# A hybrid decoder layer on eight cores: ten units of x turned by DMA, weights asked for later, a start, a look-ahead and a bank edit

## The chip, the cores and the metric

The kernel runs on the 8 cores of one Trainium2 chip. Every core runs the same program on its own eighth of the tokens. The metric is the device time of the slowest core, in microseconds (us).

## The reference

The reference is one layer of a decoder with two branches that share one input projection:

```python
xn = _rms_norm(h, norm_w)
p = jnp.einsum('ntd,de->nte', xn, w_in)
q, k, v, z_a, b, c, hc, z_b, g_a, g_b = jnp.split(p, _split_points(), axis=-1)
q = _rope(_rms_norm(q...), pos); k = _rope(_rms_norm(k...), pos)
o_a = attend(q, k, v, sinks)                      # window of 128 keys, sinks
u = jnp.where(valid, c * hc, 0)
o_b = b * _causal_conv(concat(prefix, u), conv_w)  # width 3
br_a = (o_a * silu(z_a)) @ w_proj_a
br_b = (o_b * silu(z_b)) @ w_proj_b
mixed = sigmoid(g_a) * br_a + sigmoid(g_b) * br_b
return h + mixed @ w_out, k, v, u_ext
```

There are 16384 prompt tokens (with 16 meta tokens ahead) and 128 samples of 8 tokens; the model width is 1024. Outputs are y, and the new windows of keys, values and convolution inputs.

## The kernel before

**Tiling.** A core has 18 units of 128 tokens: 16 of the prompt, the unit SAMPLE and the unit HALO (the 128 prompt tokens ahead of its own). x is read as [128 tokens, 1024], normed, and turned into `xnT`, [128 channels, 8 channel blocks, tokens], bf16, which is what every matmul of the input projection reads. Five column tiles cover the tokens: t = 1 to 4 of 512 columns, and the small tile t = 0 with SAMPLE and four columns of edges (130 or 132 columns).

**The x stage.** Units come in the order `XU` (0 to 11, SAMPLE, HALO, 12 to 15); index i below is the place in it, so that i = 12 is SAMPLE, 13 is HALO and 14 to 17 are the prompt units 12 to 15. For each i: SP loads `xbuf` (six buffers, L566); "N": ScalarE squares it with a sum (`square_x`, L900) and GpSimd takes the root (`root_x`, L1441, L1444); "Y": VectorE writes the normed `xnb` (four buffers, `norm_x`, L1069); "X": TensorE transposes it in 8 matmuls against the identity (L708) and ScalarE copies the result out of PSUM into `xnT` (L913). SP's first 16 loads are in the list `FIRST`; "C" is VectorE's cast of the first 8 weight blocks (L1236).

**The convolution branch.** Items k are pairs (j, t) of a channel block and a column tile; for each, four groups of 8 matmuls (ty 0 to 3: c, h, z_b, b), named `("B", k, ty)` in the plan (L734), or piecewise `("U", ...)` where a tile is begun before all its units are there (L717). ScalarE evicts c (L930), takes the gate (L946) and the first tap (L957); VectorE forms u = c*h (`make_u`, L1175), the taps (L1110, L1117), `times_b` (L1136) and the product into `obT` (`gate_conv`, L1153). Each of the four groups goes into the PSUM bank that `conv_bank` names, and `wait_conv` waits for the reader of what stood there. j = 0 and 1 (items 0 to 9, `K_PRE`) are done while x still comes.

**The later stages.** From item 10 on, the q/k/v projection ("Q", L753) alternates with the convolution; it uses the banks 2 to 5. `("L", "wq0")` and the like are GpSimd's loads of its weights (L1430), cast on the way. SP turns q and k by DMA (L624). Tile (7,0) is item `K_Q`, the first after the q/k/v stage. Then come attention, merge and output projection.

**What sets the order.** `make_plan` writes out one list of events by hand and by a few rates; every engine walks the same list and issues its own share of each event in that order. Semaphores say when. SP's issues of the x stage stand ahead of its walk of the list.

## Time and profile before

| | |
|---|---|
| median of 3 runs | 782.6 us (782.0 to 784.21) |
| the profiled execution | 782.73 us |
| its span, slowest core (5) | 781.5 us |
| spans of the 8 cores | 776.8 to 781.5 us |
| PE busy | 745.0 us, 95% |
| VectorE, ScalarE busy | 484.9 us, 376.5 us |
| HBM | 137 GB/s over the span |

The span runs from the first to the last instruction of a core; the device time has some 1.2 us around it. Engines are PE (TensorE), PEld (its weight loads), DVE (VectorE), ACT (ScalarE), POOL (GpSimd) and SP (SyncE, which only issues DMA here). In the rows, the number in brackets is the idle time of the engine just ahead, with what ended it.

### The profile page before, as it was taken

The numbers are of one execution on the slowest core, as the hardware profiler recorded it, in microseconds if no ns is written. First come the engines' busy times: TensorE is split into PE (matmuls) and PEld (weight loads), VectorE is DVE, ScalarE is ACT, GpSimd is POOL, SyncE is SP. The second block draws the span as 40 slices with busy tenths as digits, with TensorE's granted clock in tenths as the row PEclk, the third lists the DMA queues.
The fourth block names the chain that finished last, engine by engine and source line by source line (L and its number), as shares of the span: only waits on it lengthen the run. The fifth ranks groups of instructions, "written<-read, shape, count | busy, mean of one in ns | idle before, by whom it ended". The sixth has DMA issues, their size and how long they took to land.

```text
span 781.5 us, 15919 instructions; the slowest of 8 cores (776.8 to 781.5 us)
## 1 busy us (share of the span) xinstructions
PE 745.0 (95%) x5060; PEld 393.9 (50%) x5060; DVE 484.9 (62%) x821; ACT 376.5 (48%) x911; POOL 89.7 (11%) x184
## 2 busy tenths in 40 slices
PE   1978999999999999899999999999999999999998
PEld 1756654444444444356555666665544444444443
DVE  2666677888888978755788577767532332333443
ACT  2666464468988888855555545545211111111000
POOL 1132234010101001100000111112111111100000
PEclk9999999999999999999999999999999999999999
...
GB/s 253 322 141 187 52 86 31 34 148 52 107 57 115 96 60 107 102 123 9 49 42 68 76 76 75 83 76 79 132 55 55 55 73 204 101 1 44 334 281 148
DMA packets 72625, 81.83 MB, mean 105 GB/s; under 512 B 47520, under 2 KB 48288, under 8 KB 71904
## 3 DMA queue, kind: packets, MB, share of 16 engines
...
q1 hardware_dynamic: 55872, 47.63, 23.3%
...
q14 instruction: 38, 0.31, 0.1%
HBM read 93.78 MB, written 13.51 MB: 137 GB/s over the span
## 4 chain that ended last, share of the span: by engine, by line
PE 81%; DVE 5%; issue 5%; ACT 5%; DMA 2%; POOL 0%; DVEq 0%; ACTq 0%; SPq 0%; POOLq 0%
PE p_pair L871 28%; PE p_pair L734 20%; PE p_pair L753 10%; PE p_pair L888 8%; PE p_pair L796 7%; PE p_pair L777 2%; PE p_pair L836 2%; PE p_pair L826 2%; PE p_pair L717 1%; ACT s_qb L1013 1%; DMA s_oT<-s_onb 1%; DVE s_xnb L1069 1%; DMA s_idf<-ident 1%; PE p_pair L708 1%; ACT s_xsq L900 1%
## 5 line engine op out<-in xcount | busy, mean ns | idle before, releaser
L734 PE MATMUL p_pair<-s_xnT,s_ring 128*128 128x512 bf16 (+2 forms) x1152 | 225.2, 346 | 6.3 <-DVE s_gbuf L1127 3.3
L734 PEld LDWEIGHTS p_pair<-s_xnT,s_ring 128*128 128x128 bf16 x1152 | 102.0, 97 | 112.9 <-issue 11.8
L871 PE MATMUL p_pair<-s_xnT,s_ring 128*128 128x512 bf16 x512 | 121.0, 378 | 0.0
L753 PE MATMUL p_pair<-s_wqkv,s_xnT 128*128 128x512 bf16 x416 | 98.0, 379 | 0.0
L1034 ACT ACTIVATE s_PT<-p_pair 128x1024 bf16<-128x1024 f32 x66 | 67.6, 1024 | 53.1 <-PE p_pair L777 52.0
L871 PEld LDWEIGHTS p_pair<-s_xnT,s_ring 128*128 128x128 bf16 x512 | 49.2, 97 | 57.5 <-issue 0.5
L796 PE MATMUL p_pair<-s_xnT,s_wza 128*128 128x256 bf16 (+1 forms) x576 | 70.7, 267 | 1.0 <-DVE s_za L1208 1.0
L1422 POOL DMA_DIRECT2D s_ring<-w_g x64 | 33.9, 539 | 318.0 <-PE p_pair L836 118.8
L1013 ACT ACTIVATE s_qb<-s_qr,s_rq 128x64 bf16<-128x64 f32 x272 | 68.7, 335 | 0.3 <-ACT s_rq L1005 0.3
L753 PEld LDWEIGHTS p_pair<-s_wqkv,s_xnT 128*128 128x128 bf16 x416 | 40.2, 97 | 47.4
L1223 DVE SCALAR_TENSOR_TENSOR s_sgb<-s_sgb,p_pair 128x512 f32<-128x512 f32 x32 | 21.9, 685 | 63.0 <-PE p_pair L871 63.0
L871 PE MATMUL p_pair<-s_qT,s_ring 128*128 128x512 bf16 x256 | 60.4, 379 | 0.0
L871 PE MATMUL p_pair<-s_obT,s_ring 128*128 128x512 bf16 x256 | 60.4, 379 | 0.0
L796 PEld LDWEIGHTS p_pair<-s_xnT,s_wza 128*128 128x128 bf16 x576 | 48.5, 97 | 20.5 <-issue 15.2
L1061 ACT ACTIVATE s_sgb<-p_pair 128x512 f32<-128x512 f32 x32 | 19.1, 598 | 78.0 <-PE p_pair L871 78.0
L888 PE MATMUL p_pair<-s_wo,s_mix 128*128 128x512 bf16 x256 | 55.4, 379 | 0.0
L1058 ACT ACTIVATE s_sga<-p_pair 128x512 f32<-128x512 f32 x32 | 19.1, 597 | 74.5 <-PE p_pair L871 74.5
L1216 DVE SCALAR_TENSOR_TENSOR s_sga<-s_sga,p_pair 128x512 f32<-128x512 f32 x32 | 21.9, 684 | 43.3 <-PE p_pair L871 43.3
L986 ACT ACTIVATE s_sq<-p_pair 128x512 f32<-128x512 f32 (+1 forms) x52 | 26.9, 518 | 37.9 <-PE p_pair L753 37.8
L1405 DVE SCALAR_TENSOR_TENSOR s_xo<-p_pair,s_xo 128x512 f32<-128x512 f32 x34 | 23.5, 691 | 34.4 <-PE p_pair L888 34.4
L1318 DVE TENSOR_TENSOR s_tCS<-p_pair,s_rot 128x1024 f32<-128x1024 f32 x34 | 41.3, 1216 | 0.0
L888 PEld LDWEIGHTS p_pair<-s_wo,s_mix 128*128 128x128 bf16 x256 | 25.0, 98 | 30.2
...
## 6 DMA issues: line engine op xcount, KB each, us to landing
...
s_xbuf<-xin SPq DMA_DIRECT2D x18, 512.0 KB, 8.0
s_xo<-xin SPq DMA_DIRECT2D x17, 512.0 KB, 9.8
...
s_wst<-w_b SPq DMA_DIRECT2D x8, 512.0 KB, 8.0
s_wqkv<-w_qkv POOLq DMA_DIRECT2D x6, 512.0 KB, 10.4
...
```

What stands on the lines that cost most here:

```text
L734: ins = e.matmul(o, lhsT=ring[ch % RING][:, kk, :], rhs=xnT[:, kk, c0:c0 + width], start=(kk == 0), stop=(kk == 7))
L753: ins = e.matmul(bank(Q_BANK[t % 4]), lhsT=xnT[:, k, xcol(u)], rhs=wqkv[w % 2][:, k, :], start=(k == 0), stop=(k == 7))
L796: ins = e.matmul(bank(ZA_BANK[f % 2])[:, j * w:(j + 1) * w], lhsT=wza[j0 + j][:, k, :], rhs=xnT[:, k, c0:c0 + w], start=(k == 0), stop=(k ...
L871: ins = e.matmul(merge_bank(*ev), lhsT=ring[ch % RING][:, k, :], rhs=(xnT, qT, xnT, obT)[ty][:, k, c0:c0 + 512], start=(k == 0), stop=(k = ...
L888: ins = e.matmul(bank(n % 8), lhsT=mix_of(u)[:, k, :], rhs=wo[:, k, h * 512:(h + 1) * 512], start=(k == 0), stop=(k == 7))
L986: e.activation(out=sq[n % 2][:, 0:w], in_=acc[:, 0:w], func=AF.Square).then_inc(s_sq, 1)
L1013: ins = e.activation(out=qb[n % NQB][:, h * 64:(h + 1) * 64], in_=qr[n % 3][:, h * 64:(h + 1) * 64], func=AF.Copy, scale=rq[n % 2][:, h:h ...
L1034: ins = e.activation(out=p, in_=SC[:], func=AF.Exp, scale=0.125)
L1216: e.scalar_tensor_tensor(out=sga[m % 2][:], in0=sga[m % 2][:], scalar=1.0, in1=merge_bank("M", m, 1), op0=ALU.add, op1=ALU.mult).then_inc( ...
L1318: e.tensor_tensor(out=products(n).rearrange("p t (h d) -> p t h d", d=64), in0=heads(bank(Q_BANK[n % 4]), nh).unsqueeze(1).broadcast_to([1 ...
L1405: e.scalar_tensor_tensor(out=xv, in0=bank(n % 8), scalar=0.5, in1=xv, op0=ALU.mult, op1=ALU.add).then_inc(s_ya, 1)
L1422: e.dma_start(out=ring[ch % RING][:].rearrange("p k n -> p (k n)"), in_=src).then_inc(d_ring[ch % RING], 16)
```

## The change

1. Ten units of x (i from 8 on, `NXT` = 8) are no longer transposed by TensorE and evicted by ScalarE. SP issues two DMA transposes for each (512 channels each), between its loads of x. Each xnb buffer has a semaphore `d_xt`, and TensorE waits for the units that it reads (`wait_unit`). VectorE's norm of unit i waits for the turning of unit i - 4 from i = 12 on.
2. `xnT` moves so that each unit's columns begin at an aligned address; HALO gets columns of its own 16 behind EDGE, and ScalarE copies the two edge columns from them (event "E", ahead of the small tile's first group, that waits for `s_edge` of 2).
3. The norm look-ahead grows by one: three units ahead for "N", two for "Y".
4. The identity is loaded ahead of the norm weights, and cast behind the first square. Loads of `FIRST` wait for an entry no earlier than the norm weights.
5. The first q/k/v weights are asked for after 16 norms and behind the last root, the second ones after all norms, at Q 1 in the list.
6. Item `K_Q`, the small tile (7,0), uses the banks 6, 7, 0, 1 in place of 6, 5, 6, 5, with the waits moved to match.

```diff
-NXB, NXN, NWS = 6, 4, 5
+NXB, NXN, NWS, NXT = 6, 4, 5, 8
...
-FIRST = [("x", 0), ("nw", 0), ("id", 0), ("w", 0), ("x", 1), ("w", 1), ("x", 2), ("w", 2), ("x", 3), ("w", 3), ("x", 4), ("w", 4),
+FIRST = [("x", 0), ("id", 0), ("nw", 0), ("w", 0), ("x", 1), ("w", 1), ("x", 2), ("w", 2), ("x", 3), ("w", 3), ("x", 4), ("w", 4),
...
     def next_x(i):
 
-        add("X", i)
+        if i < NXT:
+            add("X", i)
+        if i + 3 < NX:
+            add("N", i + 3)
         if i + 2 < NX:
-            add("N", i + 2)
-        if i + 1 < NX:
-            add("Y", i + 1)
-        if i in (9, 13):
-            add("L", "wq%d" % (i // 4 - 2))
+            add("Y", i + 2)
+        if i == 15:
+            add("L", "wq0")
...
     k = ITEM[1, 1]
     for e in whole(k):
-        if e == 1:
+        conv(k, e)
+        if e == 0:
             plan += [("C", 6)]
+        elif e == 1:
+            plan += [("X", 5), ("N", 6), ("C", 7)]
         elif e == 2:
-            plan += [("C", 7)]
-        conv(k, e)
-        if e == 1:
-            plan += [("X", 5)]
-    plan += [("N", 6), ("Y", 6), ("N", 7)]
+            plan += [("Y", 6), ("N", 7)]
+    plan += [("Y", 7)]
     for e in range(3):
         add("F", k, e)
+    plan += [("N", 8)]
...
     k = ITEM[0, 0]
+    plan.append(("E", HALO))
...
-            if t == NX:
+            if t == 1:
+                add("L", "wq1")
...
-            return (6, 7, 0, 1)[e] if k < K_Q else (6, 5, 6, 5)[e]
+            return (6, 7, 0, 1)[e] if k <= K_Q else (6, 5, 6, 5)[e]
...
-        xnT = sb("xnT", -32, [128, 8, TOK + 2], BF16)
+        xnT = sb("xnT", -256, [128, 8, TOK + 16], BF16)
...
-            return slice(EDGE + 2, EDGE + 130) if u == HALO else ucol(u)
+            return slice(EDGE + 16, EDGE + 144) if u == HALO else ucol(u)
...
+        def wait_unit(e, i):
+
+            if i < NXT:
+                e.wait_ge(s_xev, i + 1)
+            else:
+                e.wait_ge(d_xt[i % NXN], 32 * ((i - NXT) // NXN + 1))
...
-                    wait_first(*FIRST[0 if n == 4 else n - 5])
+                    wait_first(*FIRST[0 if n == 4 else max(n - 5, 2)])
...
-            for i in range(10, NX):
-                load_x(i)
+            def turn_x(i):
+
+                e.wait_ge(s_xn, i + 1)
+                for h in range(2):
+                    e.dma_start_transpose(out=xnT[:, 4 * h:4 * h + 4, xcol(XU[i])],
+                                          in_=xnb[i % NXN][:, 512 * h:512 * h + 512]).then_inc(d_xt[i % NXN], 16)
+
+            for i in range(10, NX + NXB):
+                if i - NXB >= NXT:
+                    turn_x(i - NXB)
+                if i < NX:
+                    load_x(i)
...
-                elif k == K_Q and ty == 1:
+                elif k == K_Q + 1 and ty == 0:
+                    e.wait_ge(s_cev, K_Q + 1)
+                elif k == K_Q + 1 and ty == 1:
                     e.wait_ge(s_rp, NQ)
                     e.wait_ge(s_ssum, NQ)
                 elif k > K_Q and ty < 2:
                     e.wait_ge((s_g, s_y3)[ty], k)
-                elif k >= K_Q and ty >= 2:
+                elif k > K_Q and ty >= 2:
...
-                    e.wait_ge(s_xev, XI[q + n - 1] + 1)
+                    for u in range(q, q + n):
+                        wait_unit(e, XI[u])
...
-                        e.wait_ge(s_edge, 1)
+                        e.wait_ge(s_edge, 2)
...
-                            e.wait_ge(s_u, K_Q)
+                            e.wait_ge(s_u, K_Q + 1)
...
-            e.wait_ge(d_id, 16)
-            e.copy(out=ident[:], in_=idf[:]).then_inc(s_id, 1)
             for ev in plan:
                 if ev[0] == "N":
                     square_x(ev[1])
+                    if ev[1] == 0:
+                        e.wait_ge(d_id, 16)
+                        e.copy(out=ident[:], in_=idf[:]).then_inc(s_id, 1)
+                elif ev[0] == "E":
+                    wait_unit(e, XI[HALO])
+                    e.copy(out=xnT[:, :, EDGE + 2:EDGE + 4], in_=xnT[:, :, EDGE + 16:EDGE + 18]).then_inc(s_edge, 1)
...
-                if i >= NXN:
+                if i >= NXN + NXT:
+                    e.wait_ge(d_xt[i % NXN], 32 * ((i - NXN - NXT) // NXN + 1))
+                elif i >= NXN:
                     e.wait_ge(s_xtr, i - NXN + 1)
...
-                    e.wait_ge(s_xn, (10, 14)[i])
+                    e.wait_ge(s_xn, (16, NX)[i])
```

In the rows of the instruction order below, `s_xbuf_83` to `_88` are the six x buffers, `s_xnb_89` to `_92` the four normed ones, `s_ring_79` to `_82` four weight blocks.

**ScalarE, from the gate of tile (1,2) to the c eviction of the small tile (0,0), before.** L900 is a square, L913 an eviction of turned x, L946 a gate, L957 a first tap, L926 and L930 the small tile.

```order
L946 ACTIVATE s_gbuf<-p_pair 128x512 [waits s_zb_mm]
L957 ACTIVATE s_ybuf<-s_ubuf_105,s_convw 128x512 [waits s_u_done]
L913 COPY s_xnT<-p_pair 128x8x128 [waits s_x_turned]
L900 ACTIVATE s_xsq_94,s_ssx_55<-s_xbuf_84 128x1024 [waits s_x1_full,s_x_squared,s_x_rinv]
L913 COPY s_xnT<-p_pair 128x8x128 [waits s_x_turned]
L900 ACTIVATE s_xsq_93,s_ssx_56<-s_xbuf_85 128x1024 [waits s_x2_full,s_x_squared,s_x_rinv]
L913 COPY s_xnT<-p_pair 128x8x128 [waits s_x_turned]
L900 ACTIVATE s_xsq_94,s_ssx_57<-s_xbuf_86 128x1024 [waits s_x3_full,s_x_squared,s_x_rinv]
L930 COPY s_cbuf<-p_pair 128x512 [waits s_u_done,s_c_mm]
L942 COPY s_ubuf_107<-s_ubuf_105 128x2 [waits s_ob_done,s_tap0]
L946 ACTIVATE s_gbuf<-p_pair 128x512 [waits s_zb_mm]
L957 ACTIVATE s_ybuf<-s_ubuf_106,s_convw 128x512 [waits s_u_done]
L926 COPY s_us_108<-s_stT 128x16x2 [waits s_state_full]
L930 COPY s_cbuf<-p_pair 128x132 [waits s_u_done,s_c_mm]
```

**The same stretch, changed.** L927 is a square, L977 a gate, L988 a first tap, L939 the new edge copy.

```order
L977 ACTIVATE s_gbuf<-p_pair 128x512 [waits s_zb_mm]
L988 ACTIVATE s_ybuf<-s_ubuf_105,s_convw 128x512 [waits s_u_done]
L927 ACTIVATE s_xsq_93,s_ssx_56<-s_xbuf_85 128x1024 [waits s_x2_full,s_x_squared,s_x_rinv]
L927 ACTIVATE s_xsq_94,s_ssx_57<-s_xbuf_86 128x1024 [waits s_x3_full,s_x_squared,s_x_rinv]
L927 ACTIVATE s_xsq_93,s_ssx_54<-s_xbuf_87 128x1024 [waits s_x4_full,s_x_squared,s_x_rinv]
L961 COPY s_cbuf<-p_pair 128x512 [waits s_u_done,s_c_mm]
L973 COPY s_ubuf_107<-s_ubuf_105 128x2 [waits s_ob_done,s_tap0]
L977 ACTIVATE s_gbuf<-p_pair 128x512 [waits s_zb_mm]
L988 ACTIVATE s_ybuf<-s_ubuf_106,s_convw 128x512 [waits s_u_done]
L939 COPY s_xnT<-s_xnT 128x8x2 [waits s_xn1_turned]
L957 COPY s_us_108<-s_stT 128x16x2 [waits s_state_full]
L961 COPY s_cbuf<-p_pair 128x132 [waits s_u_done,s_c_mm]
```

The three evictions are gone, and the squares are those of one unit later. The edge copy stands behind the first tap of tile (0,3), which waits for VectorE's product (`s_u_done`); it waits itself for the turning of HALO.

**VectorE on the same stretch, changed.** From `gate_conv` of tile (1,2) (L1186); L1102 is a norm, L1208 a product u, L1143 a tap.

```order
L1186 TENSOR_TENSOR s_obT<-s_ybuf,s_gbuf 128x512 [waits s_conv_b,s_zb_gate]
L1102 SCALAR_TENSOR_TENSOR s_xnb_91<-s_xbuf_85,s_rsx_60,s_nwb 128x1024 [waits s_x_rinv,s_xn2_turned]
L1102 SCALAR_TENSOR_TENSOR s_xnb_92<-s_xbuf_86,s_rsx_61,s_nwb 128x1024 [waits s_x_rinv,s_xn3_turned]
L1208 TENSOR_TENSOR s_ubuf_106<-s_cbuf,p_pair 128x512 [waits s_c_evicted,s_h_mm,s_tap0]
L1143 SCALAR_TENSOR_TENSOR s_ybuf<-s_ubuf_106,s_convw,s_ybuf 128x512 [waits s_tap2,s_carried]
```

Two norms stand between `gate_conv` and the product u of tile (0,3); they now wait for a turning by DMA (`s_xn2_turned`, `s_xn3_turned`).

**SP behind its first loads of x, before.** L566 is a load of x, L602 the rotary table.

```order
L566 DMA s_xbuf_87<-xin 128x1024 [waits s_x_normed]
L566 DMA s_xbuf_88<-xin 128x1024 [waits s_x_normed]
L602 DMA s_rot<-rot 128x2304
L607 DMA s_wqk<-q_norm_w 128x64
L607 DMA s_wqk<-k_norm_w 128x64
```

**The same, changed, from unit 14 on.** L579 is a load of x, L617 a turning, L625 the rotary table.

```order
L579 DMA s_xbuf_87<-xin 128x1024 [waits s_x_normed]
L617 DMA_TRANSPOSE s_xnT<-s_xnb_92 128x4x128 [waits s_x_normed]
L617 DMA_TRANSPOSE s_xnT<-s_xnb_92 128x4x128
L579 DMA s_xbuf_88<-xin 128x1024 [waits s_x_normed]
L617 DMA_TRANSPOSE s_xnT<-s_xnb_89 128x4x128 [waits s_x_normed]
L617 DMA_TRANSPOSE s_xnT<-s_xnb_89 128x4x128
L617 DMA_TRANSPOSE s_xnT<-s_xnb_90 128x4x128 [waits s_x_normed]
L617 DMA_TRANSPOSE s_xnT<-s_xnb_90 128x4x128
L617 DMA_TRANSPOSE s_xnT<-s_xnb_91 128x4x128 [waits s_x_normed]
L617 DMA_TRANSPOSE s_xnT<-s_xnb_91 128x4x128
L617 DMA_TRANSPOSE s_xnT<-s_xnb_92 128x4x128 [waits s_x_normed]
L617 DMA_TRANSPOSE s_xnT<-s_xnb_92 128x4x128
L617 DMA_TRANSPOSE s_xnT<-s_xnb_89 128x4x128 [waits s_x_normed]
L617 DMA_TRANSPOSE s_xnT<-s_xnb_89 128x4x128
L617 DMA_TRANSPOSE s_xnT<-s_xnb_90 128x4x128 [waits s_x_normed]
L617 DMA_TRANSPOSE s_xnT<-s_xnb_90 128x4x128
L625 DMA s_rot<-rot 128x2304
L630 DMA s_wqk<-q_norm_w 128x64
L630 DMA s_wqk<-k_norm_w 128x64
```

Each load is preceded by the two turnings of one unit; twelve turnings follow the last load, and the rotary table and the constants stand behind all of them.

**TensorE at tile (7,0) and the first group of (7,1), before.**

```order
L734 MATMUL p_pair<-s_xnT,s_ring_79 128x132 [waits s_ring4_full,s_c_evicted]
L734 MATMUL p_pair<-s_xnT,s_ring_79 128x132 x7
L734 MATMUL p_pair<-s_xnT,s_ring_80 128x132 [waits s_ring5_full,s_rope_products,s_q_ssum]
L734 MATMUL p_pair<-s_xnT,s_ring_80 128x132 x7
L734 MATMUL p_pair<-s_xnT,s_ring_81 128x130 [waits s_ring6_full,s_c_evicted]
L734 MATMUL p_pair<-s_xnT,s_ring_81 128x130 x7
L734 MATMUL p_pair<-s_xnT,s_ring_82 128x130 [waits s_ring7_full,s_u_done]
L734 MATMUL p_pair<-s_xnT,s_ring_82 128x130 x7
L734 MATMUL p_pair<-s_xnT,s_ring_79 128x512 [waits s_zb_gate]
```

**The same, changed.**

```order
L761 MATMUL p_pair<-s_xnT,s_ring_79 128x132 [waits s_ring4_full,s_c_evicted]
L761 MATMUL p_pair<-s_xnT,s_ring_79 128x132 x7
L761 MATMUL p_pair<-s_xnT,s_ring_80 128x132 [waits s_ring5_full,s_u_done]
L761 MATMUL p_pair<-s_xnT,s_ring_80 128x132 x7
L761 MATMUL p_pair<-s_xnT,s_ring_81 128x130 [waits s_ring6_full,s_zb_gate]
L761 MATMUL p_pair<-s_xnT,s_ring_81 128x130 x7
L761 MATMUL p_pair<-s_xnT,s_ring_82 128x130 [waits s_ring7_full,s_conv_b]
L761 MATMUL p_pair<-s_xnT,s_ring_82 128x130 x7
L761 MATMUL p_pair<-s_xnT,s_ring_79 128x512 [waits s_c_evicted]
```

The third and fourth group no longer wait for the first two to be read out (`s_c_evicted`, `s_u_done`) but for the readers of the tile before; tile (7,1) begins when c is evicted, and not when the gate is done.

## Rows read from the trace of the kernel before

**Rows 1.** The page, busy time of each engine over the span

```profile
PE 745.0 (95%) x5060; PEld 393.9 (50%) x5060; DVE 484.9 (62%) x821; ACT 376.5 (48%) x911; POOL 89.7 (11%) x184
```

**Rows 2.** Spans and mean granted clock of two cores

```profile
core 5: 781.5 us, clock 0.995
core 6: 780.1 us, clock 1.000
```

**Rows 3.** Start: landings after issue; ScalarE and TensorE in order of time

```profile
s_xbuf<-xin SPq DMA_DIRECT2D x1, 512.0 KB, 4.1
...
s_idf<-ident SPq DMA_DIRECT2D x1, 64.0 KB, 7.4
...
9.49 0.30 ACT L905 CAST s_ident<-s_idf 128x128 bf16<-128x128 f32 x1 [7.15 <-DMA s_idf<-ident]
...
13.47 1.01 PE L708 MATMUL p_pair<-s_ident,s_xnb 128*128 128x128 bf16 x8 [13.47 <-DVE s_xnb L1069]
...
34.11 3.61 PE L734 MATMUL p_pair<-s_xnT,s_ring 128*128 128x512 bf16 x16 [0.39 <-DVE s_ring L1236]
```

**Rows 4.** Groups by line, 30 to 90 us: busy, mean ns, idle before, releaser

```profile
L717 PE MATMUL p_pair<-s_xnT,s_ring 128*128 128x128 bf16 (+1 forms) x234 | 20.3, 242 | 0.7 <-ACT s_xnT L913 0.7
L1069 DVE SCALAR_TENSOR_TENSOR s_xnb<-s_xbuf,s_rsx,s_nwb 128x1024 bf16<-128x1024 f32 x13 | 16.7, 1282 | 7.8 <-POOL s_rsx L1444 6.9 <-PE p_pair L708 0.9
...
L900 ACT ACTIVATE s_xsq<-s_xbuf 128x1024 bf16<-128x1024 f32 x12 | 12.7, 1060 | 0.0
L708 PE MATMUL p_pair<-s_ident,s_xnb 128*128 128x128 bf16 x104 | 8.1, 222 | 7.2 <-DVE s_xnb L1069 7.2
...
L900 ACT ACTIVATION_READ_ACCUMULATOR s_xsq<-s_xbuf 128x1 f32 x12 | 2.3, 194 | 0.0
...
L1117 DVE SCALAR_TENSOR_TENSOR s_ybuf<-s_ubuf,s_convw,s_ybuf 128x512 f32<-128x512 f32 (+1 forms) x6 | 4.5, 748 | 0.3
```

**Rows 5.** TensorE in order of time, and the clock of 75 to 90

```profile
65.49 3.66 PE L717 MATMUL p_pair<-s_xnT,s_ring 128*128 128x256 bf16 x32
...
72.98 1.89 PE L734 MATMUL p_pair<-s_xnT,s_ring 128*128 128x512 bf16 x8
77.14 0.61 PE L708 MATMUL p_pair<-s_ident,s_xnb 128*128 128x128 bf16 x8 [2.27 <-DVE s_xnb L1069]
77.58 3.39 PE L734 MATMUL p_pair<-s_xnT,s_ring 128*128 128x512 bf16 x8
...
99.78 1.89 PE L753 MATMUL p_pair<-s_wqkv,s_xnT 128*128 128x512 bf16 x8
...
75.00:90.00 15.00, 12.87 (x114) 9.35 (x115) 10.09 (x23) 8.52 (x18) 1.48 (x4) 0.89 0.27 53
```

**Rows 6.** SP's turnings of q, and of keys beside weight loads (155 to 165)

```profile
L624 SPq DMA_TRANSPOSE s_qT<-s_qb x34: 1180/1185/9742, 175.5 to 332.5; - x34
DMA to landing us min/median/max: 2.4/2.5/23.3
...
s_KT<-s_qb SPq DMA_TRANSPOSE x3, 10.4
```

**Rows 7.** DMA issues: an x load alone, then loads of 56 to 58

```profile
s_xbuf<-xin SPq DMA_DIRECT2D x1, 512.0 KB, 3.8
...
s_rot<-rot SPq DMA_DIRECT2D x1, 1152.0 KB, 15.2
s_xbuf<-xin SPq DMA_DIRECT2D x1, 512.0 KB, 10.9
...
s_wqkv<-w_qkv POOLq DMA_DIRECT2D x2, 512.0 KB, 12.9
```

**Rows 8.** TensorE at tile (7,0), in order of time

```profile
343.28 1.08 PE L734 MATMUL p_pair<-s_xnT,s_ring 128*128 128x132 bf16 x16
344.68 1.14 PE L734 MATMUL p_pair<-s_xnT,s_ring 128*128 128x130 bf16 x16 [0.31 <-ACT s_cbuf L930]
347.45 3.56 PE L734 MATMUL p_pair<-s_xnT,s_ring 128*128 128x512 bf16 x8 [1.64 <-DVE s_gbuf L1129]
```

More of the change, by code:

```diff
@@ L342, in build_program @@
     ncs_d = dout("nc_s", [128, 256])
-    BASE = 16544
-    R1 = 145600
+    BASE = 16768
+    R1 = 145504
     R2 = R1 + 13696
@@ L456, in build_program @@
         wo = sb("wo", R2 + 32896, [128, 8, 1024], BF16)
-        xo = [sb("xo%d" % i, 110592 + 4096 * i, [128, D]) for i in range(4)]
+        xo = [sb("xo%d" % i, 110496 + 4096 * i, [128, D]) for i in range(4)]
         xo += [sb("xo%d" % (i + 4), 4096 * i, [128, D]) for i in range(9)]
@@ L464, in build_program @@
         d_st, s_id = sem("state_full"), sem("id_cast")
+        d_xt = [sem("xn%d_turned" % i) for i in range(NXN)]
         d_ws, s_wc = [sem("wst%d_full" % i) for i in range(NWS)], sem("w_cast")
```

24 lines of the change are left out of this document (13 added, 11 removed).

## The prediction

> **What bounds the kernel now.** I read the page's busy shares first, then the spans of the cores, the waits around the first 100 us, and the rows of the few places that the diff touches. TensorE is busy for 95% of the span [rows 1], so a change pays only where it removes TensorE work or TensorE waits. The cores end at different times [rows 2]: core 5 is slowest at 781.5, but core 6, whose granted clock is 1.000, ends at 780.1, and core 5 has a clock of 0.995. The time is that of the slowest core, so both have to be followed. The profiled execution took 782.73 us, 1.2 more than its span, and stands 0.1 above the median of 782.6; I add 1.2 to every span.
>
> TensorE first works at 13.47 [rows 3]. From 30 to 90 it waits 7.2 us ahead of its turning groups (normed x late) and 0.7 for the eviction of turned x [rows 4]; each group of 8 holds it from 77.14 to 77.58, 0.44 us [rows 5]. One wait, before 77.14, is followed by 8 matmuls that take 3.39 us in place of 1.89 as at 72.98: the granted clock is at its 1.2 GHz level there (0.89 in the mean of 75 to 90) [rows 5]. That cost core 5 some 1.7 us; core 6 lost nothing to the clock. From 99.78 (the first q/k/v matmul) TensorE has next to no waits until the banks of tile (7,0) [rows 8], so what is won before 99.78 stays won.
>
> **The sum, part by part.**
>
> *Identity first.* ScalarE stands until 9.49 for the identity, though x 0 landed 4.1 us after it was asked for, and squares x 0 only then [rows 3]. With the square first and the identity ahead of the norm weights, the norm waits for those weights, that land at the latest when the identity does now, 7.4 after its issue [rows 3]. The first turning then comes near 10, 3 us earlier. But x 1 and the block weights still come at the rate of the loads. Walking the order on with the durations of rows 4 gives 2.8 earlier at x 1, 2.4 at x 3, 1.9 at x 5, and at the third 512-column group of tile (1,1), which waits for a cast of weights at 34.11 [rows 3], 1.5. Bounds: 0 (weights set everything) to 3. I take **-1.5**.
>
> *Ten units without TensorE.* 80 matmuls go: 10 x 0.44 = **-4.4**. Ten evictions of about 1 us go from ScalarE, which gives no time by itself.
>
> *Waits that go.* The 7.2 and 0.7 [rows 4] go. A bracket also hides some 0.16 per wait, as busy spans overlap (72.98 plus 8 x 0.216 is 74.71, 2.43 before 77.14, where the row says 2.27 [rows 5]); for seven waits 1.1. Together **-9.0**. The clock loss of 1.7 on core 5 goes with its gap.
>
> *Waits that come.* I walked ScalarE and VectorE forward in the new order, with 1.06 + 0.19 for a square, 1.28 for a norm and 0.75 for a tap [rows 4], and SP with 1.18 for each of the 20 issues, some 2.7 per unit with the load of x in between. A half lands 2.5 after its issue [rows 6], plus up to 2 where an x load (3.8 alone [rows 7]) is ahead on the same queue.
> - Units 6 and 7 are still turned by TensorE and wait for their evictions: 0.5 + 0.35.
> - Units 10 and 11: TensorE, which had them at 65.49 [rows 5], asks for them near 55.5; SP reaches unit 11 at 50.5 and its halves land near 56. 0.6.
> - The edge copy. The new ScalarE instruction stands behind three squares and the ybuf tap of tile (0,3). The tap needs the product u, which on VectorE stands behind two norms. By the walk the two norms end at 61, u at 61.8, the tap at 62.5, the edge near 62.7. TensorE is done with its four 256-column pairs by 59.6. Some 3.0 us of a wait which the kernel before did not have. Bounds: 0 (edge in time) to 5.
> - Tile (0,4) starts on banks whose times_b of tile (1,3) is late by 1.1, since VectorE's two last norms are in between.
> - Unit 17. GpSimd now asks for the first q/k/v weights right after the last root, and SP turns unit 17 some 2 us behind that. A load of x issued 1.3 us behind that same weight load took 10.9 us in place of 3.8, and the weights 12.9 [rows 7]; turnings of keys beside the third weight load took 10.4 in place of 2.5 [rows 6]. So unit 17 lands near 81, and TensorE asks for it near 78.5. I take 2.5; bounds 0 and 6.
> Together **+8.1**.
>
> *q/k/v weights and tables later.* Asked near 70 with a landing of 12.9, the weights are there at 83, before the first q/k/v group at about 91. The rotary table is issued behind the last turning, near 75; at 15.2 [rows 7] it lands by 90. Nothing, but with little cover: past 91 VectorE's first table product is late, its conv products stand behind it, and TensorE with them, one for one. Second weights: asked near 91, first used 60 us later; nothing.
>
> *Banks of tile (7,0).* The four groups of 130 columns run on four banks and not on two. The waits of 0.31 and 1.64 [rows 8] go; the groups' length, 4 x 0.44 from 343.28, would have let the next tile start at 345.05 and not 347.45. Between 1.95 and 2.4; **-2.2**. On core 5 the 8 matmuls at 347.45 also take 3.56, the lower clock again, 1.7 more.
>
> Sum without clock: -1.5 - 4.4 - 9.0 + 8.1 - 2.2 = -9.0. Core 6: 780.1 - 9.0 = 771.1. Core 5: 781.5 - 9.0 - 3.4 = 769.1. The slowest is core 6, and with 1.2 around it the time is **772.3**.
>
> **A page against the row.** The rows say that a turning beside a weight load takes 10.4 and not 2.5 [rows 6], as if it stood behind it. The Trainium skill, "DMA: Bandwidth & Descriptors", section on queues, rings and completion order, says that each DMA engine goes round the queues that have work, packet by packet. By that rule unit 17, whose data is small, would take about twice its time alone, 5 us as an estimate, and land ahead of need; the sum would be 2.5 less, 769.8. I go by the row.
>
> **Rivals.**
> - *Unit 17 is not held up.* If the two queues share evenly, it lands twice as late as alone, 2 x 2.5 = 5 instead of 10.4; any landing under 8 is in time. No wait, 2.5 less: **769.8**; with a shorter edge wait down to 768. For it: a turning holds little of the queue, and unit 17's first half may be through before the weights flow. Against it: the 10.4 and 10.9 [rows 6, 7]. Chance 0.25.
> - *The clock falls in the edge wait.* On core 5 a gap of 2.27 was followed by 3.4 us at the low level, while core 6 kept 2.4 GHz all along [rows 2]. If the new 3.0 us gap does this on the slowest core: +1.7, **774.0**. Chance 0.15.
> - *Turning becomes the bound.* If a half beside x loads takes 5 to 8 us and not 2.5 to 4.5, each of the two places that ask for units just turned (10/11 and the edge) is later by some 2.5: **777**. Chance 0.12.
> - *The bank waits only move,* or the start gives nothing because weights set it: 2.2 or 1.5 back, **774.5**. The second tile's own banks could be the next wait. Chance 0.05.
> - *Slower.* Four xnb buffers: the norm of unit 13 waits for the turning of 9, that of 17 for the turning of 13. With landing L, unit 17 is there at about 43 + 3 x (L + 1.6). Before, TensorE took unit 17 at about 89 (99.78 less 0.4, 6.9 and 3.5 of matmuls behind it, at 0.216 for each of 512 columns), and the bank edit gives 2.2, so the change loses as soon as unit 17 comes past 91: **L over 14.4**. The largest landing of a turning in the trace is 23.3 [rows 6], beside several weight loads; that would give 118, 27 past 91, and a time near **809**; 16 us gives 96 and **787**. Against it: from 42 to 70 the new order has no weight load in flight. Chance 0.03.
>
> **How the numbers follow.** The forecast, 770.5 to 774, has 0.40. The range takes in the rivals but the last and the far end of the turning-bound one: 767.5 to 778.5. About 0.3% (2.3 us) is what a measurement of this kernel can tell from no change. Faster by more than that means under 780.3: all cases but the last and a piece of the turning-bound one, 0.93. Within: 0.04, slower: 0.03.
>
> **What would show it.** Eight turning groups on TensorE, not 18; first TensorE work near 10; the first q/k/v matmul near 91 (core 5), where 99.78 stood; a TensorE wait released by the edge copy of about 3 us near 60; a wait for a DMA of unit 16 or 17 near 79; none of the two waits at (7,0), and no half-clock stretch near 345. Wrong would be: a turning in the x stage that lands in over 5 us (the third rival), a wait of VectorE's norm for a turning, a rotary table that lands past the first q/k/v group, or an edge in time, which would make it near 769.

## The result and the profile after

The changed kernel takes **780.4 us** (median of 9 runs, 779.1 to 781.3), the kernel before 782.7 in the same comparison: a ratio of 0.9966, 95% interval 0.9956 to 0.9976. That is 2.3 us faster where the prediction said 10 (772.3, range 767.5 to 778.5). The sign was right, the size was not.

Spans of the changed kernel, with the mean granted clock:

```profile
core 4: 770.2 us, clock 0.997
core 5: 778.4 us, clock 0.993
core 6: 776.5 us, clock 0.991
core 7: 779.7 us, clock 0.993
```

Core 7 is now the slowest, and no core of this execution has 1.000 any more [rows 2]. In the first 100 us, two of eight cores showed a stretch at the 1.2 GHz level before (0 and 5); now all eight do, and seven of them twice. The page's busy line, and its group of TensorE's column pieces (the helper's line 743):

```profile
PE 741.4 (95%) x4980; PEld 393.4 (50%) x4980; DVE 485.3 (62%) x821; ACT 367.5 (47%) x902; POOL 97.3 (12%) x184
...
L743 PE MATMUL p_pair<-s_xnT,s_ring 128*128 128x128 bf16 (+1 forms) x384 | 37.2, 262 | 15.4 <-DMA s_xnT<-s_xnb 8.6
```

The 80 matmuls and ten evictions are gone [rows 1]: the change does what it says. But 8.6 us of waits for DMA-turned units have come. TensorE of core 7 in order of time, and then core 2 at the waits for unit 11 and for the edge copy:

```profile
10.90 1.01 PE L733 MATMUL p_pair<-s_ident,s_xnb 128*128 128x128 bf16 x8 [10.90 <-DVE s_xnb L1102]
...
15.77 1.01 PE L743 MATMUL p_pair<-s_xnT,s_ring 128*128 128x128 bf16 x8 [1.60 <-DVE s_ring L1269]
...
34.63 3.61 PE L761 MATMUL p_pair<-s_xnT,s_ring 128*128 128x512 bf16 x16 [0.66 <-DVE s_ring L1269]
...
54.24 3.65 PE L743 MATMUL p_pair<-s_xnT,s_ring 128*128 128x256 bf16 x32
60.62 5.32 PE L743 MATMUL p_pair<-s_xnT,s_ring 128*128 128x256 bf16 x32 [2.72 <-DMA s_xnT<-s_xnb]
66.60 10.72 PE L761 MATMUL p_pair<-s_xnT,s_ring 128*128 128x132 bf16 x96 [0.67 <-ACT s_xnT L939]
...
79.77 2.78 PE L743 MATMUL p_pair<-s_xnT,s_ring 128*128 128x256 bf16 x24 [1.57 <-DVE s_ybuf L1169]
88.44 5.63 PE L743 MATMUL p_pair<-s_xnT,s_ring 128*128 128x256 bf16 x32 [5.89 <-DMA s_xnT<-s_xnb]
...
101.28 1.89 PE L780 MATMUL p_pair<-s_wqkv,s_xnT 128*128 128x512 bf16 x8
```

```profile
60.79 3.65 PE L743 MATMUL p_pair<-s_xnT,s_ring 128*128 128x256 bf16 x32 [2.93 <-DMA s_xnT<-s_xnb]
66.55 12.35 PE L761 MATMUL p_pair<-s_xnT,s_ring 128*128 128x132 bf16 x96 [2.10 <-ACT s_xnT L939]
```

Three things are to be seen. The turning begins 2.6 us earlier than on core 5 before (10.90 for 13.47), but the third 512-column group of tile (1,1) starts at 34.63, where it started at 34.11 [rows 3]. These are two different cores; in the mean of the eight the turning begins at 10.1 where it began at 12.3, and that group at 33.1 where it began at 33.5. Two waits for a DMA, 2.72 for unit 11 and 5.89 for unit 17, are each followed by 32 matmuls that take 5.32 and 5.63 in place of 3.65 as at 54.24: the clock. And the first q/k/v matmul stands at 101.28, not at the forecast 91. Over the eight cores it stands between 92.6 and 101.4, before between 97.4 and 100.4. Core 2 kept its clock behind the first wait and lost it behind the second, shorter one: its 96 matmuls take 12.35, where core 7 has 10.72. Core 4 fell only once. The windows of the two stretches of core 7 (columns: span, then busy and count of PE, PEld, DVE, ACT, POOL, then the granted clock, DMA share, GB/s):

```profile
60.60:66.00 5.40, 5.32 (x32) 3.91 (x32) 3.33 (x4) 1.93 (x6) 2.54 (x2) 0.68 1.15 155
...
88.40:94.00 5.60, 5.56 (x33) 4.19 (x34) 0.69 (x1) 1.29 (x3) 1.31 (x3) 0.63 0.66 195
```

VectorE's norm of index 8 on core 7, then SP's queue in order of time, with GpSimd's load of the first q/k/v weights and the rotary table, and then the time from issue to landing of SP's turnings from 43 to 50 and from 74 to 80:

```profile
43.78 1.28 DVE L1102 SCALAR_TENSOR_TENSOR s_xnb<-s_xbuf,s_rsx,s_nwb 128x1024 bf16<-128x1024 f32 x1
...
45.13 2.56 SPq L617 DMA_TRANSPOSE s_xnT<-s_xnb  x2
47.79 1.10 SPq L579 DMA_DIRECT2D s_xbuf<-xin  x1
48.99 2.46 SPq L617 DMA_TRANSPOSE s_xnT<-s_xnb  x2
51.55 0.52 SPq L579 DMA_DIRECT2D s_xbuf<-xin  x1
52.16 2.45 SPq L617 DMA_TRANSPOSE s_xnT<-s_xnb  x2
...
55.34 2.47 SPq L617 DMA_TRANSPOSE s_xnT<-s_xnb  x2
...
73.72 1.29 POOL L1463 DMA_DIRECT2D s_wqkv<-w_qkv  x2
...
82.29 0.56 SPq L625 DMA_DIRECT2D s_rot<-rot  x1
```

```profile
DMA to landing us min/median/max: 3.5/4.5/4.6
...
DMA to landing us min/median/max: 2.6/10.7/12.2
```

SP's first turning waits for its norm, which ends at 45.06. From there a unit costs SP 3.2 us (48.99, 52.16, 55.34), and unit 11, reached at 55.34 and not at 50.5, lands near 60.5. The first half of unit 16 lands in 2.6 us; its second half and both of unit 17, turned beside the weights asked for at 73.72, land 10 to 12 us behind their issue. On the eight cores the halves beside the weights take 6.9 to 12.2.

What went as forecast lies behind 101 us: none of the two waits at tile (7,0) [rows 8] is left, nor the half-clock stretch there.

```profile
342.95 1.95 PE L823 MATMUL p_pair<-s_xnT,s_wza 128*128 128x128 bf16 x32
344.74 3.72 PE L761 MATMUL p_pair<-s_xnT,s_ring 128*128 128x132 bf16 x40
348.29 1.95 PE L823 MATMUL p_pair<-s_xnT,s_wza 128*128 128x128 bf16 x32
```

From the first q/k/v matmul to the first attention matmul it is 254.1 us (254.5 on core 4), where a core with no clock loss there had 256.5.

### The profile page after: what moved, and what is told of

It reads as the page before. It is cut to its first block, busy times and chain, and to the rows that moved or that the text cites. A ratio compares the mean times of both kernels' runs of the same rounds, so it can differ in the third digit from the quotient of the medians.

```text
span 779.7 us, 15781 instructions; the slowest of 8 cores (770.2 to 779.7 us)
## 1 busy us (share of the span) xinstructions
PE 741.4 (95%) x4980; PEld 393.4 (50%) x4980; DVE 485.3 (62%) x821; ACT 367.5 (47%) x902; POOL 97.3 (12%) x184
## 4 chain that ended last, share of the span: by engine, by line
PE 82%; DMA 5%; DVE 4%; issue 3%; ACT 3%; SPq 2%; DVEq 0%; POOL 0%; ACTq 0%; POOLq 0%
PE p_pair L898 28%; PE p_pair L761 20%; PE p_pair L780 10%; PE p_pair L915 8%; PE p_pair L823 7%; PE p_pair L804 2%; PE p_pair L743 2%; PE p_pair L863 2%; DMA s_xnT<-s_xnb 2%; SPq L617 2%; PE p_pair L853 2%; DMA s_oT<-s_onb 1%; ACT s_qb L1044 1%; DMA s_wst<-w_b 1%; DMA s_nwb<-norm_w 1%
## 5 line engine op out<-in xcount | busy, mean ns | idle before, releaser
L761 PE MATMUL p_pair<-s_xnT,s_ring 128*128 128x512 bf16 (+2 forms) x1152 | 220.6, 344 | 5.2 <-DVE s_gbuf L1160 3.2
L761 PEld LDWEIGHTS p_pair<-s_xnT,s_ring 128*128 128x128 bf16 x1152 | 102.4, 98 | 110.2 <-issue 7.6
L898 PEld LDWEIGHTS p_pair<-s_xnT,s_ring 128*128 128x128 bf16 x512 | 49.6, 98 | 57.1 <-issue 0.5
L898 PE MATMUL p_pair<-s_qT,s_ring 128*128 128x512 bf16 x256 | 60.5, 379 | 0.0
L898 PE MATMUL p_pair<-s_obT,s_ring 128*128 128x512 bf16 x256 | 60.5, 379 | 0.0
L743 PE MATMUL p_pair<-s_xnT,s_ring 128*128 128x128 bf16 (+1 forms) x384 | 37.2, 262 | 15.4 <-DMA s_xnT<-s_xnb 8.6
L743 PEld LDWEIGHTS p_pair<-s_xnT,s_ring 128*128 128x128 bf16 x384 | 31.0, 109 | 21.1 <-issue 17.6
```

Source lines behind the costliest of these rows:

```text
L743: ins = e.matmul(bank(conv_bank(k, ty))[:, c0:c0 + 128 * n], lhsT=ring[ty][:, kk, :], rhs=xnT[:, kk, q * 128:(q + n) * 128], start=(kk == ...
L761: ins = e.matmul(o, lhsT=ring[ch % RING][:, kk, :], rhs=xnT[:, kk, c0:c0 + width], start=(kk == 0), stop=(kk == 7))
L898: ins = e.matmul(merge_bank(*ev), lhsT=ring[ch % RING][:, k, :], rhs=(xnT, qT, xnT, obT)[ty][:, k, c0:c0 + 512], start=(k == 0), stop=(k = ...
```

## The experiments

All are compared with the kernel before on the same chip (782.5 to 783.9).

**1. The bank edit alone**, on the kernel before, with the waits of that tile moved as in the change (not shown here).

```diff
-            return (6, 7, 0, 1)[e] if k < K_Q else (6, 5, 6, 5)[e]
+            return (6, 7, 0, 1)[e] if k <= K_Q else (6, 5, 6, 5)[e]
```

> The kernel before with the bank edit alone (tile (7,0) on four banks). Theory: the edit works as forecast, on every core, and adds to the rest: the two waits at (7,0) go, from the first q/k/v matmul to the first attention matmul 254.1 us in place of 256.5, and the time falls by 2.4, to 780.3. Then everything ahead of the first q/k/v matmul gave nothing in the changed kernel. Rival (the waits only move, to the second tile's banks): the same 256.5 and no change of the time.

780.9, ratio 0.9964 (0.9951 to 0.9978), and 254.1 to 254.2 between those two matmuls on seven cores (core 5, with a wait of 3.05 for a DMA ahead of the last of them, has 257.3). The bank edit by itself is worth as much as the whole change. All the rest together, on which some 7 us of the forecast rested, came to nothing.

**2, 3. Units 8 to 11, then all units, by TensorE again.**

```diff
-NXB, NXN, NWS, NXT = 6, 4, 5, 8
+NXB, NXN, NWS, NXT = 6, 4, 5, 12
```

(18 in the third.)

> The changed kernel with six units turned by DMA and not ten: units 8 to 11 are turned by TensorE again. Theory (SP takes 3.2 us per unit and a half lands 4 us behind its issue, so units 10 and 11 come late, and the clock falls behind that wait): the wait of 2.7 to 3.7 us near 60 goes on all cores and with it the half-clock stretch behind it (1.7 us, core 6 more); 4 x 0.44 = 1.8 us of turning come back. First q/k/v matmul some 3 us earlier, time 777 to 778. Rival (norms set the pace; the DMA is only what shows last): the wait takes the name of the norm or of an eviction, and the time stays at 780.4 or rises to 782 by the turning.

> The changed kernel with no unit turned by DMA: look-ahead, identity first, late q/k/v weights, the edge copy and the banks stay, TensorE turns all 18 units and ScalarE evicts them. Theory (the turnings by DMA and the clock behind their waits ate the gain): the waits for turned units, 2.7 to 3.7 and 4 to 5.9 us, and the half-clock stretches go, 4.4 us of TensorE work come back: 773 to 776. Rival (ten evictions of about 1 us are what made norms late in the kernel before): waits for the norm come back, some 4 to 7 us of them, and the time is 778 to 782.

The second missed: 781.4 (0.9982). The wait for units 10 and 11 did go, but the next took its place. The edge copy was now late by 3.0 to 3.1 on every core, the clock fell there, and unit 17 was as late as ever (1.6 to 6.1). ScalarE has four evictions more here; that they add to the wait is not shown, as the ninth run, without them, has 2.1 to 3.1. Core 2:

```profile
67.59 12.38 PE L761 MATMUL p_pair<-s_xnT,s_ring 128*128 128x132 bf16 x96 [3.01 <-ACT s_xnT L939]
...
90.74 6.19 PE L743 MATMUL p_pair<-s_xnT,s_ring 128*128 128x256 bf16 x32 [6.09 <-DMA s_xnT<-s_xnb]
```

The third came as the theory had it: **774.7** (0.9888, 0.9874 to 0.9903), though TensorE turns ten units more. Neither waits for norms nor a second half-clock stretch came back; a wait of 2.8 for the edge copy is left, and the first q/k/v matmul stands at 92.0 to 95.9. So the old waits go without any turning by DMA, and the turning by DMA gives back what that is worth. That it is the look-ahead that takes them away (with the order of events in tile (1,1) that comes with it) follows by elimination, as the first, sixth and seventh runs each take out another part; it was not run by itself.

**4. The first q/k/v weights behind unit 17's turning.**

```diff
+                elif i == 0:
+                    e.wait_ge(d_xt[(NX - 1) % NXN], 32 * ((NX - 1 - NXT) // NXN + 1))
                 else:
-                    e.wait_ge(s_xn, (16, NX)[i])
+                    e.wait_ge(s_xn, NX)
```

> The changed kernel with the first q/k/v weights asked for only when unit 17 has been turned. Theory (these weights, asked for at 73.7, hold up the turnings of units 16 and 17, that land 10 to 12 us behind their issue): the halves land in 3 to 5 us, the wait near 88 of 4 to 5.9 us goes on the slow cores, and the second half-clock stretch with it; the weights land near 90, ahead of their first use. First q/k/v matmul at 95 to 97, time 774 to 776. Rival (turnings are late by SP's own queue, with or without the weights): unit 17 lands past 86 all the same, and the time stays within 1 us of 780.4.

784.3 (1.0013), slower; the expectation missed in time and was right in its mechanism. No core waits for unit 17, and on core 6 its turnings land in 2.4 to 4.0 us. But GpSimd stands 6.9 us for them, the block weights behind come beside the q/k/v weights and the rotary table, and TensorE waits for those, 1.2 to 7.7 us on the eight cores. Core 6 (GpSimd, then TensorE):

```profile
82.02 1.29 POOL L1465 DMA_DIRECT2D s_wqkv<-w_qkv  x2 [6.94 <-DMA s_xnT<-s_xnb]
...
102.00 1.04 PE L761 MATMUL p_pair<-s_xnT,s_ring 128*128 128x132 bf16 x8 [7.67 <-DMA s_ring<-w_b]
```

**5, 6, 7. All units by TensorE without the edge copy; then, each on its own, the weights early and the start undone.** `NXT` is 18 in all three. The halo unit is evicted straight to its old columns:

```diff
-            return slice(EDGE + 16, EDGE + 144) if u == HALO else ucol(u)
+            return slice(EDGE + 2, EDGE + 130) if u == HALO else ucol(u)
...
-    plan.append(("E", HALO))
```

For the sixth, the first two q/k/v weights are asked for behind 10 and 14 norms, as in the kernel before. For the seventh, the cast of the identity is back ahead of the first square, and:

```diff
-FIRST = [("x", 0), ("id", 0), ("nw", 0), ("w", 0),
+FIRST = [("x", 0), ("nw", 0), ("id", 0), ("w", 0),
...
-                    wait_first(*FIRST[0 if n == 4 else max(n - 5, 2)])
+                    wait_first(*FIRST[0 if n == 4 else n - 5])
```

> All 18 units turned by TensorE as in the third experiment (774.7), and the halo unit evicted straight beside the edge columns as in the kernel before, so that the edge copy of ScalarE goes. Theory: the wait of 2.8 us for that copy near 65 goes and with it the half-clock stretch that half of the cores showed: 772, and with it a version that beats both kernels. Rival (ScalarE is late by its queue, not by the copy): the wait becomes one for the eviction of the halo unit or for VectorE, and the time stays at 774 to 775.

> As the fifth experiment, with the first two q/k/v weights asked for where the kernel before asks for them (10 and 14 norms done). Theory: with no turning in flight nothing needs the queues then, apart from x loads, which have lead; the time is that of the fifth within 1 us. Rival (the later request was worth something by itself, since x loads beside weights take 10.9 us in place of 3.8): waits for norms of the last units, 2 to 4 us slower.

> As the fifth experiment, with the start of the kernel before (norm weights ahead of the identity, identity cast first, the loads' waits as they were). Theory (the start gives almost nothing on slow cores, since the casts of the first block weights set the first groups): within 1 us of the fifth. Rival (my forecast's term of 1.5 was right and something else hid it): 1.5 to 3 slower.

773.1 (0.9875, 0.9862 to 0.9889), 773.8 and 773.2. In the fifth, no wait of TensorE from 38 us to the first q/k/v matmul is longer than 1.52 us, and the clock is whole on every core of the profiled execution; the slowest ones:

```profile
core 0: 772.0 us, clock 1.000
...
core 7: 771.6 us, clock 1.000
```

The later request for the weights is worth nothing that these runs can tell (0.6 us), and so is the start: identity first, the square ahead of it and the changed waits of the loads give 0.1 us.

**8, 12. Four last units by DMA, weights early; then with one turning per unit.**

```diff
-NXB, NXN, NWS, NXT = 6, 4, 5, 8
+NXB, NXN, NWS, NXT = 6, 4, 5, 14
```

> As the sixth experiment (all edits but the late weights and the edge copy), with the last four units, 14 to 17, turned by DMA and the ten others by hand of TensorE. Theory: with the weights asked for some 20 us ahead of these turnings, unit 17 lands in under 6 us and no wait for it is left over 1 us; 4 x 0.44 = 1.8 us of TensorE work go: 770 to 772. Rival (a turning late in the x stage is slow with or without that weight load, as the queue also holds what SP issues behind it): waits for units 16 and 17 of 2 us and more, clock falls, 774 or above.

> As the eighth experiment (units 14 to 17 by DMA, weights early, no edge copy; 775.1), with one turning of 8 blocks per unit. Theory: SP is through two issues earlier at unit 17, which lands some 2 us earlier; the waits of 0.3 to 2.9 for it go on the slow cores and with them the half-clock stretches: 771 to 773, the same as or under the fifth. Rival (VectorE, with norms of four units in a row behind the tile, ends last there): waits for VectorE of 2.1 stay and the time is 774 to 775.

775.1 and 775.3, level with each other and some 1.4 above the sixth. The 1.8 us of turning saved go for the most part into waits for VectorE: 0.95, 0.66 and 2.11 us from 66 on, on core 1 of both, where the sixth has 0.50 and 1.52, and 0.34 for a norm. In the eighth some cores wait for unit 17 or for block weights besides, and the clock falls on some; where the rest of the difference lies is not shown. Both missed their theory; the twelfth met its rival, waits of 2.1 for VectorE.

**9. One DMA of 8 blocks per unit**, in the changed kernel; the waits for it count 16 and not 32.

```diff
-                for h in range(2):
-                    e.dma_start_transpose(out=xnT[:, 4 * h:4 * h + 4, xcol(XU[i])],
-                                          in_=xnb[i % NXN][:, 512 * h:512 * h + 512]).then_inc(d_xt[i % NXN], 16)
+                e.dma_start_transpose(out=xnT[:, :, xcol(XU[i])],
+                                      in_=xnb[i % NXN][:]).then_inc(d_xt[i % NXN], 16)
```

> The changed kernel with each unit turned by one DMA of 8 blocks and not by two of 4. Theory (SP is the queue in which units 10 and 11 stand: two issues of 1.23 us and a load of x are 3.2 us per unit, TensorE wants one in about 1.8): if the issue costs 1.2 us whatever its size, SP takes 2 us per unit, unit 11 lands some 4 us earlier, the wait of 2.7 to 3.7 near 60 goes or is under 1, and the time is 776 to 778, the wait for unit 17 staying. Rival (the issue takes its time by blocks): an issue of 2.4 us, the same wait, 780.4 and no gain.

778.2 (0.9947). An issue takes 1.4 to 1.8 us in the rows below (1.2 to 3.1 on core 2) where two took 2.46, a unit 2.1 to 2.8 us of SP, and the wait for units 10 and 11 falls to 0.7 to 1.8. SP on core 6:

```profile
42.78 1.36 SPq L616 DMA_TRANSPOSE s_xnT<-s_xnb  x1
...
44.86 1.80 SPq L616 DMA_TRANSPOSE s_xnT<-s_xnb  x1
...
47.39 1.79 SPq L616 DMA_TRANSPOSE s_xnT<-s_xnb  x1
```

So SP's queue is the cause of most of the first wait. Part of the gain went into the edge, 2.1 to 3.1 late, and the wait for unit 17 stayed (1.0 to 4.9).

**10. The changed kernel with the weights early** (asked for behind 10 and 14 norms).

> The changed kernel, ten units by DMA, with the q/k/v weights asked for where the kernel before does (10 and 14 norms done). Theory (whatever is in flight beside a weight load lands late): the wait of 4 to 5.9 for unit 17 goes, but units 9 to 11, turned beside the first weights, land in 8 to 12 us and TensorE waits for them near 60 for 6 to 9 us: 782 to 786. Rival (it is the end of the x stage that makes unit 17 late, not the weights): waits near 60 stay at 3, unit 17 is as late as before, and 780 again.

785.6 (1.0034). Unit 17 is in time on all cores, and the turnings that are now beside the weights are late: TensorE waits 7.9 to 10.3 for them, longer than the 6 to 9 expected. Core 7:

```profile
65.38 5.65 PE L741 MATMUL p_pair<-s_xnT,s_ring 128*128 128x256 bf16 x32 [10.29 <-DMA s_xnT<-s_xnb]
```

**11. TensorE turns all, and the ten turnings run besides.** SP writes them to a place nobody reads (two buffers in turn, so each turning also waits for the one two units before to land); it also waits for the last four to land ahead of the rotary table. The changed kernel does neither. The edit in part:

```diff
+                if i >= 10:
+                    e.wait_ge(d_xt[(i - 2) % NXN], 32 * ((i - 10) // NXN + 1))
                 for h in range(2):
-                    e.dma_start_transpose(out=xnT[:, 4 * h:4 * h + 4, xcol(XU[i])],
+                    e.dma_start_transpose(out=xdump[i % 2][:, 4 * h:4 * h + 4, :],
...
+            for i in range(14, 18):
+                e.wait_ge(d_xt[i % NXN], 32 * ((i - 8) // NXN + 1))
             e.dma_start(out=rot[:], in_=tab_d).then_inc(d_rot, 16)
```

> All units turned by TensorE as in the fifth experiment (773.1), and units 8 to 17 turned by SP's DMAs besides, in a place that nobody reads; norms and the rotary table wait for them as in the changed kernel. This tells what the turnings cost others from what waiting for them costs. Theory (only the waits for turned data hurt, and what they do to the clock): 773 to 774.5, no half-clock stretch. Rival (the turnings hold up x loads, weights and norms): waits of TensorE for norms or ring weights of 2 us and more, 776 to 780.

787.3 (1.0072), which missed both. Up to the first q/k/v matmul (90.7 to 94.9) the trace is that of the fifth, so the turnings hurt nobody but those who wait for them. Then the table is late: on core 6 it is issued at 88.8, the last of the constants behind it lands near 109.7, and VectorE stands for it; core 0 is shown behind it.

```profile
109.69 2.56 DVE L1317 TENSOR_TENSOR s_tabk<-s_rot,s_wqk 128x2304 f32<-128x2304 f32 x1 [13.77 <-DMA s_esink_s<-sinks_s]
```

```profile
81.86 0.33 SPq L629 DMA_DIRECT2D s_rot<-rot  x1
...
90.68 1.89 PE L784 MATMUL p_pair<-s_wqkv,s_xnT 128*128 128x512 bf16 x8
...
103.14 1.02 PE L765 MATMUL p_pair<-s_xnT,s_ring 128*128 128x130 bf16 x8 [6.31 <-DVE s_ybuf L1173]
```

This is the "little cover" of the prediction, priced: 6 to 14 us of TensorE. The waits that this run adds are not all of it. Core 0 asks for the table at 81.86, no later than core 7 of the changed kernel (82.29); what differs is that TensorE reaches its first q/k/v matmul at 90.68 and not at 101.28. How much of the loss on the other cores is the added waits was not separated.

**13, 14, 15. The weights at 64; then with one turning per unit and the edge copy on GpSimd; then with units 8 to 11 by TensorE.**

```diff
-        if i == 15:
+        if i == 13:
             add("L", "wq0")
```

```diff
+        if i == 13:
+            add("E", HALO)
...
-    plan.append(("E", HALO))
...
+                elif ev[0] == "E":
+                    wait_unit(e, XI[HALO])
+                    e.tensor_copy(out=xnT[:, :, EDGE + 2:EDGE + 4], in_=xnT[:, :, EDGE + 16:EDGE + 18]).then_inc(s_edge, 1)
```

> The changed kernel with one line moved: GpSimd asks for the first q/k/v weights behind the root of unit 16 (near 64) and no longer behind that of unit 17 (near 74). Nothing is queued behind a wait for a turning, as it was in the fourth experiment. Theory (unit 17 is late because these weights are asked for 2 us ahead of its turning): the weights are through by 77, units 14 and 15 turn slowly with cover, unit 17 lands in 3 to 5 us, the wait of 4 to 5.9 us on the slow cores falls under 1.5, and the second half-clock stretch goes: 774 to 777. Rival (the wait goes to units 14 and 15 or to the block weights, as in the fourth experiment): a wait of the same 4 us under another name, 779 to 783.

> As the thirteenth, with one turning of 8 blocks per unit (the ninth gained 2.2 by it) and the edge copy on GpSimd, ahead of its root of unit 16, in place of ScalarE, where it stood behind three squares. Theory (all the losses of the x stage are waits for turned data and what the clock does behind them): waits near 58 of 0.7 to 1.8, for the edge under 1.5, for unit 17 under 1.5, few half-clock stretches: 770 to 773, level with the fifth or under it, as 4.4 us of turning on TensorE are gone. Rival (without these VectorE and ScalarE are late all the same): 774 to 776.

> As the fourteenth, with units 8 to 11 turned by TensorE (six by DMA). Theory: the wait near 58 goes (0.7 to 1.8), 1.8 us of turning come back, and ScalarE has four evictions more: within 1 us of the fourteenth. Rival (ScalarE's queue is what makes the edge and the last units late): waits for ScalarE or VectorE of 2 to 3 us, 2 us above the fourteenth.

The thirteenth is 781.4 (0.9988, 0.9968 to 1.0008), and its cores are of two kinds. On 1, 3, 5 and 7 the halo unit's turning is through before the weights flow: edge waits of 0.4 to 1.5, none for unit 17, spans of 769.5 to 771.1. On 0, 2, 4 and 6 the halo unit is beside the weights, and the edge copy is late with it, by 4.6 to 9.6; spans of 773.2 to 780.5. Core 1 issues the last half of the halo unit at 61.7 and asks for the weights at 62.55: the two halves land in 4.6 and 5.6 us. Core 2 asks for the weights at 61.22 and issues its last half at 61.5: it lands in 10.7. Core 2, then core 1, in the same execution:

```profile
72.79 13.36 PE L761 MATMUL p_pair<-s_xnT,s_ring 128*128 128x132 bf16 x96 [9.56 <-ACT s_xnT L939]
...
66.86 10.72 PE L761 MATMUL p_pair<-s_xnT,s_ring 128*128 128x132 bf16 x96 [1.25 <-ACT s_xnT L939]
```

No core waits for unit 17, so the weights beside it were the cause in the changed kernel. The rival was right too, in half of the cores: the delay went to another unit.

The fourteenth puts the edge copy ahead of the weights on GpSimd, so the halo unit is always through: **771.7** (0.9867, 0.9850 to 0.9884), the lowest of all medians, within the interval of the fifth. The longest waits of core 6 are one for the edge and one for VectorE:

```profile
63.13 2.88 PE L761 MATMUL p_pair<-s_xnT,s_ring 128*128 128x132 bf16 x32 [2.08 <-POOL s_xnT L1486]
...
77.93 6.27 PE L743 MATMUL p_pair<-s_xnT,s_ring 128*128 128x256 bf16 x56 [1.55 <-DVE s_ybuf L1166]
91.41 1.89 PE L780 MATMUL p_pair<-s_wqkv,s_xnT 128*128 128x512 bf16 x8
```

Its first q/k/v matmul comes at 88.4 to 91.5, which is what the prediction had forecast for the change. It is not free of waits: the edge copy is still late by 1.7 to 2.5, more than the 1.5 expected, and on six of the eight cores the clock falls behind that. With units 8 to 11 by TensorE it is 774.1, 2.4 more, where the expectation was within 1 us and its rival 2 us more: the rival was right. The turning is 1.8 of it; besides, the first wait and part of the edge wait give way to one for VectorE of 2.15 on every core, behind which the clock falls on six. Core 6:

```profile
78.91 7.94 PE L743 MATMUL p_pair<-s_xnT,s_ring 128*128 128x256 bf16 x56 [2.15 <-DVE s_ybuf L1166]
```

## Why the prediction missed

- *Identity first, -1.5:* 0. The bound of 0 was the truth. The turning comes earlier, but the second block weights and the loads behind them now wait for the norm weights, and TensorE waits for their casts (1.60 before 15.77). The seventh run shows 0.1 for all of it.
- *Ten units without TensorE, -4.4:* the work went, as counted. It turns into time only where no wait takes it: the fourteenth run.
- *Waits that go, -9.0:* gone, and the third and fifth runs show that they go with no turning by DMA. The term was read on core 5 and applied to core 6, which had two waits for norms more (0.35 and 0.54, before 80.87 and 84.20): for core 6 it should have been some 1 us larger.
- *Units 10 and 11, 0.6:* **mis-sized**, 2.7 to 3.7 on the eight cores, and on four of them 0.4 to 1.8 besides for the units before. I took 1.18 per issue from turnings in a quiet stretch [rows 6] and some 2.7 per unit; here three units take SP 10.2 us (45.13 to 55.34), 3.4 each. That is 2.1 of the 4.8 us by which unit 11 is reached late. The other 2.7 are the first turning, which I had near 42.4 by that pace (50.5 less three times 2.7), and which waits for its norm until 45.06. The landing, 4.5 behind the issue, was as I had it. This is half of the rival "turning becomes the bound", which I gave 0.12, and for another reason than it named: the pace of the issues, and not the landing.
- *Edge copy, 3.0:* 0.5 to 2.1, since TensorE came later to it. That this term came out smaller is luck of the wait ahead. It returns as soon as the wait ahead of it goes (second and ninth runs). *times_b, 1.1:* 1.0 to 1.7.
- *Unit 17, 2.5:* **mis-sized**, 1.6 to 5.9, and 4.0 to 5.9 on five of the cores. The mechanism is the forecast one, and so is the landing on core 7 (10.7 in the median, where I had 10.4); but the request stood at 73.72, where I had it near 70, and SP issued the two halves only at 75.6 and 78.2. They landed near 88.4 and not 81; TensorE asked at 82.6 and not 78.5.
- *The clock, 0 on core 6:* **the step that failed in kind.** I had counted a fall as a rival of 1.7 with a chance of 0.15, as core 6 had lost nothing before. Seven cores fell behind the wait for unit 11, core 2 behind the one for the edge, and seven behind the wait for unit 17: 1.7 + 2.0 of longer matmuls on core 7 by the rows at 60.62 and 88.44.
- *q/k/v weights and tables later, 0:* nothing was lost, but in part by luck. The table was asked for at 82.29 on core 7 and not near 75, and landed in 8.8; it was in time because TensorE was 10 us late. In the eleventh run, core 0 asks for it at 81.86, comes to the first q/k/v matmul at 90.68, and waits 6.31. In the fourteenth the table is asked for at 71.7 to 74.7 and no wait for it is left.
- *Banks, -2.2:* -2.4 measured, as forecast.

For core 7 this nearly adds up. Against the forecast terms: start 1.5, unit 11 2.1, edge -2.3, times_b 0.5, unit 17 3.4, clock 3.7, together 8.9. From 91 that makes 99.9, where the trace has 101.28; 1.4 stay unassigned, and the 91 comes from core 5 of the kernel before, not from core 7. The terms also lean on each other: from the matmuls of unit 11 to those behind the edge copy core 7 takes 5.98 us with the fall (60.62 to 66.60), and core 2 5.76 without it (60.79 to 66.55), as it waits 2.10 for the edge where core 7 waits 0.67. So the first fall cost core 7 some 0.2 us of the path, and the 2.0 behind unit 17, with no wait after them to hide in, are what the clock took. So the failed steps are the two waits for turned units (0.6 and 2.5 forecast, 2.72 and 5.89 on core 7), the clock behind them (0 forecast), and the start (1.5 forecast, 0.1 measured). Most mechanisms were in the list, but they stand in series: SP's queue, the edge, VectorE and the weights come one behind the other, and the second, ninth and twelfth runs, which took one away, each met the next.

**The page against the row.** The rows decided: beside the weights a half landed in 6.9 to 12.2 us on the eight cores, and in up to 12.0 and 10.8 in the tenth and thirteenth runs. The Trainium skill, "DMA: Bandwidth & Descriptors", section on queues, rings and completion order, has each engine go round its queues by packets, from which I had estimated 5 us; the measurement decides against that estimate. It does not decide against the rule: my doubling assumed packets alike in size, which I had not looked at. On core 7 from 76 to 84, GpSimd's queue (q0) and SP's (q1) in packets, MB and share of the 16 engines' time:

```profile
q0 software_dynamic: 282, 1.04, 87.4%
q1 hardware_dynamic: 447, 0.11, 8.8%
```

A packet of the weights has some 3.7 KB and holds an engine 0.4 us, one of a turning some 250 bytes. A half of 128 KB then has some 500 packets, 33 for each engine; with one packet of the weights between any two of them it takes some 13 us, as an estimate from these rows, near the 10 to 12 measured. That this is why was not tried in a run.
